# First norm's shift folded into the bias of the pointwise convolution, its scale applied by VectorE, and a new load order for conditioning and weights

### What does this kernel compute?

```python
c_act = jax.nn.silu(c)
for i in range(DEPTH):                       # DEPTH = 2
    mod = c_act @ ada_w[i] + ada_b[i]        # [1024] @ [1024, 6144]
    sh_m, sc_m, g_m, sh_f, sc_f, g_f = jnp.split(mod, N_ADA, axis=-1)
    h = modulate(rms_norm(x, norm_mix_g[i]), sh_m, sc_m)   # norm * (1 + sc) + sh
    ...                                      # layer 0: conformer_conv, layer 1: pooling
    x = x + (1.0 + g_m)[:, None, :] * y
    h = modulate(rms_norm(x, norm_ffn_g[i]), sh_f, sc_f)
    y = swiglu_ffn(h, ffn_w_gate[i], ffn_w_up[i], ffn_w_down[i])
    x = x + (1.0 + g_f)[:, None, :] * y
return rms_norm(x, final_g)

def conformer_conv(h, w1, b1, w_dw, b_dw, ln_g, ln_b, w2, b2):
    u = h @ w1 + b1                          # 1024 -> 2048
    a, g = jnp.split(u, 2, axis=-1)
    u = a * jax.nn.sigmoid(g)
    ...                                      # causal depthwise conv, width 31
    u = jax.nn.silu(layer_norm(u, ln_g, ln_b))
    return u @ w2 + b2
```

### What was edited?

- The multiply on VectorE and the activation on ScalarE for `sc` of the first norm become one VectorE instruction, x times scale times the reciprocal root, which writes the bf16 input of `pw1` itself. The shift is left out of it.
- In its place the product of the shift with `w1` is added to the bias: a new step `bw b` for each of the 4 blocks of `w1` (32 matmuls of one column, then a VectorE add into `B1E`), ahead of the first `pw1` that uses the block.
- `mods 2` and `3` (the scale) are loaded and multiplied first, `mods 0` and `1` (the shift) after the first tile's norm. x of tile 1 is issued when `ada 1` has landed, not `ada 3`.
- `w1` blocks 0, 1 and 2 have buffers of their own, block 3 takes that of block 1; `w2` half 0 is loaded once `pw1` of chunk 1 is done.
- `ada 10` is issued ahead of `w2` half 1 and the first SwiGLU weights; `mods 10` and `11` move from k = 1 and 2 to k = 2 and 4 of the next stage.
- The stores of the last tile are issued for each chunk of channels.

```diff
@@ -131,18 +131,19 @@
 def first_order():
 
 
-    out = [("mods", 0)] + sq("a1", 0) + [("mods", 1), ("st", "a1", 0), ("rt", "a1", 0), ("rc", "a1", 0), ("mods", 2), ("mods", 3),
-                                         ("der", 0, "mix")] + [("sc", "a1", 0, c) for c in range(NCH)]
+    out = sq("a1", 0) + [("st", "a1", 0), ("rt", "a1", 0), ("rc", "a1", 0), ("mods", 2), ("mods", 3), ("der", 0, "mix")]
+    out += [("sc", "a1", 0, c) for c in range(NCH)]
     for j in TILES:
         steps = [("pw1", oc, j) for oc in range(4)]
         for oc in range(4 if j == 0 else 0):
             steps.insert(2 * oc + 1, ("mask", oc))
-        if j + 1 < NTL:
+        if j == 0:
+            nxt = sq("a1", 1) + norm("a1", 1)
+            steps = [("mods", 0), ("mods", 1), ("der", 0, "sh"), ("bw", 0)] + steps[:4] + [("bw", 1)] + steps[4:]
+            out += steps[:8] + nxt[:9] + steps[8:11] + nxt[9:11] + steps[11:] + nxt[11:]
+        elif j + 1 < NTL:
             nxt = sq("a1", j + 1) + norm("a1", j + 1)
-            if j == 0:
-                out += steps[:4] + nxt[:9] + steps[4:6] + nxt[9:11] + steps[6:] + nxt[11:]
-            else:
-                out += nxt[:8] + steps[:1] + nxt[8:11] + steps[1:2] + nxt[11:14] + steps[2:3] + nxt[14:17] + steps[3:] + nxt[17:]
+            out += nxt[:8] + steps[:1] + nxt[8:11] + steps[1:2] + nxt[11:14] + steps[2:3] + nxt[14:17] + steps[3:] + nxt[17:]
         else:
...
@@ -156,11 +157,11 @@
     for i in range(4, 9):
         after[1 + 4 * (i - 4)] += [("mods", i), ("ada", i + 1)]
     after[5].append(("der", 0, "gm"))
-    after[11].append(("w2", 0))
     for i, t in enumerate([("xb", j, c) for j in TILES for c in range(NCH)]):
         after[8 + i // 4].append(t)
     out += [("cm", c, q) for c in range(2) for q in range(4)]
     for i, (oc, j) in enumerate(base):
+        out += [("bw", oc // 2)] if j == 0 and oc % 2 == 0 else []
         out += [("pw1", oc, j)] + ([("mask", oc)] if j == 0 else []) + after[i]
     return out + [("conv", NCH - 1, g) for g in range(NG)]
 
@@ -168,7 +169,7 @@
 def order():
 
     out = first_order()
-    out += sq("a3", 0) + [("mods", 9), ("der", 0, "ffn"), ("w2", 1), ("wt", 0, 0), ("ada", 10)]
+    out += sq("a3", 0) + [("mods", 9), ("der", 0, "ffn"), ("ada", 10), ("w2", 1), ("wt", 0, 0)]
     units = [(0, 0, j) for j in TILES]
     for k in range(NTL + 3):
         tracks = []
@@ -179,8 +180,9 @@
             tracks.append((lnorm(k), 0.3 if k > 1 else 0, 0.95))
...
-        if k in (1, 2):
-            out += [("mods", 9 + k), ("ada", 10 + k)] + ([("der", 0, "gf")] if k == 2 else [])
+        if k in (2, 4):
+            n = 9 + k // 2
+            out += [("mods", n), ("ada", n + 1)] + ([("der", 0, "gf")] if k == 4 else [])
         if k == 4:
             tracks.append(([("wt", 0, 1)], 0, 1))
...
@@ -298,11 +303,11 @@
         SQ_BYTES = NCH * 416 * 2
         HA_off = carve(NCH * NT * 2)
         HA = view(HA_off, [NCH, NT], BF16)
-        ADA4 = [view(HA_off + i * NCH * ADA_BLK * 2, [NCH, ADA_BLK], BF16) for i in range(4)]
         SQF = view(HA_off + SLOT, [NCH, 416], BF16)
         MEAN = view(HA_off + SLOT + SQ_BYTES, [416], F32)
         R_off = carve(2 * SLOT + 320)
-        W1 = [view(R_off + i * NCH * 512 * 2, [NCH, 512], BF16) for i in range(2)]
+        W1_off = [R_off, R_off + NCH * 512 * 2, UV_off + 6 * NT * 2, R_off + NCH * 512 * 2]
+        W1 = [view(o, [NCH, 512], BF16) for o in W1_off]
         W2 = view(R_off, [NCH, D], BF16)
         SQA = view(R_off + NCH * D * 2, [NCH, 416], BF16)
         CM_off = R_off + NCH * D * 2
...
         ADA = view(ADA_off, [NCH, ADA_BLK], BF16)
+        ADA4 = [view(o, [NCH, ADA_BLK], BF16) for o in (UV_off + 4 * NT * 2, ADA_off, HA_off, HA_off + NCH * ADA_BLK * 2)]
         HM = view(ADA_off, [NCH, 416], BF16)
         Z_off = carve(2 * NF * 416 * 2)
...
@@ -484,7 +497,7 @@
                 e.dma_start(out=PVS, in_=pv_d).then_inc(d_pv, 16)
                 for j in TILES:
                     if j == 1:
-                        e.wait_ge(d_ada4[3], 16)
+                        e.wait_ge(d_ada4[1], 16)
                     if j in (2, 3):
...
@@ -497,14 +510,15 @@
                 for j in TILES:
                     b0, nb = blocks("fin", j)
                     a = PH * (b0 - HB)
-                    e.wait_ge(dve_y.sem, dve_y.at["y", j, NCH - 1])
-                    if j == 0:
+                    if j in (0, NTL - 1):
                         for c in range(NCH):
+                            e.wait_ge(dve_y.sem, dve_y.at["y", j, c])
                             e.dma_start(out=y_d[:, c, a:a + PH * nb].rearrange("p (s b) -> p s b", s=PH),
                                         in_=xv("fin", j, c)).then_inc(d_y, 16)
                     else:
+                        e.wait_ge(dve_y.sem, dve_y.at["y", j, NCH - 1])
                         e.dma_start(out=y_d[:, :, a:a + PH * nb], in_=X[:, :, PH * b0:PH * (b0 + nb)]).then_inc(d_y, 16)
-                e.wait_ge(d_y, 16 * (NTL - 1 + NCH))
+                e.wait_ge(d_y, 16 * (NTL - 2 + 2 * NCH))
 
             @block.gpsimd
             def _(e):
@@ -514,17 +528,19 @@
                     if i < 4:
                         e.dma_start(out=ADA4[i], in_=src).then_inc(d_ada4[i], 16)
                         return
-                    if i > 4:
+                    if i == 4:
+                        e.wait_ge(pe_mod.sem, pe_mod.at["mods", 1])
+                    else:
                         e.wait_ge(pe_mod.sem, pe_mod.at["mods", i - 1])
                     e.dma_start(out=ADA, in_=src).then_inc(d_ada, 16)
 
                 def w1(b):
-                    if b >= 2:
-                        e.wait_ge(pe_pw1.sem, pe_pw1.at["pw1", 2 * b - 3, NTL - 1])
-                    e.dma_start(out=W1[b % 2], in_=w1_d[b].rearrange("p (k c) -> p k c", k=NCH)).then_inc(d_w1[b], 16)
+                    if b == 3:
+                        e.wait_ge(pe_pw1.sem, pe_pw1.at["pw1", 3, NTL - 1])
+                    e.dma_start(out=W1[b], in_=w1_d[b].rearrange("p (k c) -> p k c", k=NCH)).then_inc(d_w1[b], 16)
 
                 def w2(h):
-                    e.wait_ge(pe_pw1.sem, pe_pw1.at["pw1", 5 + 2 * h, NTL - 1])
+                    e.wait_ge(pe_pw1.sem, pe_pw1.at["pw1", 7 if h else 1, NTL - 1])
                     if h == 1:
                         e.wait_ge(d_v[(NCH - 1) % 3], 16 * NG * ((NCH - 1) // 3 + 1))
                     a = NCH // 2
@@ -558,19 +574,20 @@
                     e.dma_start(out=d[:, :nf, :],
                                 in_=wd_d[L, :, f0 * D:(f0 + nf) * D].rearrange("p (f c) -> p f c", f=nf)).then_inc(d_rg[2][s], 16)
 
+                ada(2)
+                ada(3)
+                e.wait_ge(d_x[0], 16)
+                w1(0)
                 ada(0)
                 ada(1)
-                e.wait_ge(d_x[0], 16)
-                ada(2)
-                ada(3)
-                w1(0)
                 e.wait_ge(d_x[1], 16)
                 w1(1)
                 e.wait_ge(d_x[NTL - 1], 16)
                 e.dma_start(out=WV, in_=wv_d.rearrange("p (a r) -> p a r", r=PH)).then_inc(d_wv, 16)
+                w1(2)
                 ada(4)
-                w1(2)
                 w1(3)
+                w2(0)
                 for s in ALL:
                     if s[0] == "ada":
                         ada(s[1])
...
@@ -646,9 +663,22 @@
                                          CACT[:, kc:kc + 1], start=kc == 0, stop=kc == NCH - 1)
                     m.then_inc(pe_mod.sem, 1)
 
+                def shift_bias(s):
+                    b = s[1]
+                    e.wait_ge(d_w1[b], 16)
+                    e.wait_ge(dve_der.sem, dve_der.at[0, "sh"])
+                    one_free(s)
+                    for jj in range(4):
+                        for kc in range(NCH):
+                            m = e.matmul(PSB[1][:, jj:jj + 1], W1[b][:, kc, jj * 128:(jj + 1) * 128], SHB[:, kc:kc + 1],
+                                         start=kc == 0, stop=kc == NCH - 1)
+                    m.then_inc(pe_bw.sem, 1)
+
                 def stat(s):
                     _, k, j = s
                     n = ncols(k, j)
+                    if (k, j) == ("a1", 0):
+                        e.wait_ge(dve_const.sem, 4)
                     zero_free(s)
                     if k == "a3":
...
@@ -673,7 +703,7 @@
                     pa, pg = pair_banks(s)
                     for kc in range(NCH):
                         if oc == 0:
-                            e.wait_ge(act_tb.sem, act_tb.at["sc", "a1", j, kc])
+                            e.wait_ge(dve_h.sem, dve_h.at["sc", "a1", j, kc])
                         e.matmul(pa[:, :n], w[:, kc, jj * 128:(jj + 1) * 128], HA[:, kc, a:a + n],
                                  start=kc == 0, stop=kc == NCH - 1)
...
                     sh = mod_vec(L, 0 if mix else 3)
                     e.wait_ge(dve_tb.sem, dve_tb.at[s])
-                    a = PH * TB0[j]
                     src = cols(TB[TBS_I[s] % 2], n)
```

(75 more changed lines are left out.)

### Where does the old version spend its time?

The page is one execution under the profiler, slowest core; times in us unless marked ns, Lnnn a source line. Parts: engine busy times, 40 slices in busy tenths (PEclk is TensorE's granted clock), DMA queues, the critical chain, the costliest instruction groups (busy, mean ns, idle before and its releaser), DMA issues.

```text
span 1589.4 us, 23338 instructions; the slowest of 8 cores (1559.1 to 1589.4 us)
## 1 busy us (share of the span) xinstructions
PE 1351.8 (85%) x8104; PEld 727.8 (46%) x8104; DVE 783.6 (49%) x1248; ACT 540.1 (34%) x940; POOL 39.9 (3%) x73
## 2 busy tenths in 40 slices
PE   1588899446779999999999987788999999999884
PEld 0233465223335555555554444445555555554441
DVE  0244455237675543444444455667544444444476
ACT  1465247436754311111111166776311111111242
POOL 0000000000000000000000000000000000000000
PEclk9867789768889999999999998889999999999997
DMA  8920767656001362643404100000830303000033
GB/s 151 222 49 3 131 106 135 115 99 106 1 1 18 64 107 54 99 94 60 81 1 80 25 1 1 1 1 1 159 80 1 60 1 60 1 1 1 1 84 129
DMA packets 53472, 94.83 MB, mean 60 GB/s; under 512 B 11632, under 2 KB 45552, under 8 KB 46448
## 3 DMA queue, kind: packets, MB, share of 16 engines
q0 software_dynamic: 17104, 67.69, 24.9%
q1 hardware_dynamic: 36256, 25.64, 6.2%
HBM read 144.11 MB, written 8.39 MB: 96 GB/s over the span
## 4 chain that ended last, share of the span: by engine, by line
PE 66%; DVE 10%; DMA 9%; issue 8%; ACT 6%; SPq 1%; DVEq 0%; ACTq 0%; POOL 0%; POOLq 0%
PE ps L720 18%; PE ps L731 18%; PE ps L746 15%; DMA sb<-adaw 4%; DVE sb L1073 4%; PE ps L680 3%; PE ps L677 3%; DMA sb<-x 2%; PE ps L692 2%; PE ps L661 2%; DVE sb L1021 2%; PE ps L706 2%; ACT sb L882 1%; DMA sb<-w 1%; ACT sb L838 1%
## 5 line engine op out<-in xcount | busy, mean ns | idle before, releaser
L746 PE MATMUL ps<-sb 128*128 128x416 bf16 (+2 forms) x1760 | 354.7, 339 | 38.3 <-DVE sb L1073 38.1
L1073 DVE SCALAR_TENSOR_TENSOR sb<-ps,sb 128x416 f32<-128x416 f32 (+2 forms) x560 | 351.7, 640 | 50.2 <-PE ps L746 17.9
L720 PE MATMUL ps<-sb 128*128 128x416 bf16 (+2 forms) x1760 | 362.5, 348 | 0.0
L731 PE MATMUL ps<-sb 128*128 128x416 bf16 (+2 forms) x1760 | 350.7, 340 | 0.0
L912 ACT ACTIVATE sb<-ps 128x416 f32<-128x416 f32 (+2 forms) x220 | 112.5, 511 | 680.7 <-PE ps L720 680.3
L1067 DVE TENSOR_TENSOR sb<-ps,sb 128x416 bf16<-128x416 f32 (+2 forms) x220 | 128.7, 585 | 428.3 <-PE ps L731 422.3
L746 PEld LDWEIGHTS ps<-sb 128*128 128x128 bf16 x1760 | 166.5, 97 | 186.1 <-issue 63.3
L720 PEld LDWEIGHTS ps<-sb 128*128 128x128 bf16 x1760 | 171.5, 98 | 147.2 <-issue 14.7
L731 PEld LDWEIGHTS ps<-sb 128*128 128x128 bf16 x1760 | 168.4, 96 | 143.8 <-issue 1.7
L838 ACT ACTIVATE sb<-sb 128x416 bf16<-128x416 f32 (+5 forms) x240 | 119.9, 535 | 71.9 <-DVE sb L1073 49.9
L882 ACT ACTIVATE sb<-sb 128x416 bf16<-128x416 f32 (+3 forms) x160 | 113.1, 730 | 74.2 <-DVE sb L1021 74.1
(11 more groups left out here) (60 smaller groups left out, 696.2 us busy)
## 6 DMA issues: line engine op xcount, KB each, us to landing
sb<-adaw POOLq DMA_DIRECT2D x24, 1024.0 KB, 10.2
sb<-wg POOLq DMA_DIRECT2D x8, 1024.0 KB, 10.1
sb<-wu POOLq DMA_DIRECT2D x8, 1024.0 KB, 16.3
sb<-wd POOLq DMA_DIRECT2D x8, 1024.0 KB, 21.8
sb<-x SPq DMA_DIRECT2D x4, 1664.0 KB, 13.1
y<-sb SPq DMA_DIRECT2D x4, 1664.0 KB, 6.6
sb<-w POOLq DMA_DIRECT2D x6, 1024.0 KB, 11.5
sb<-sb SPq DMA_DIRECT2D x64, 65.5 KB, 3.5
```

What stands on the lines that cost most here:

```text
L720: m = e.matmul(cols(pair_banks(s)[0], n), ring[slot_of(L, p)][0][:, kc, fi * 128:(fi + 1) * 128], uv(k, j, kc), start=kc == 0, stop=kc == ...
L731: m = e.matmul(cols(pair_banks(s)[1], n), ring[slot_of(L, p)][1][:, kc, fi * 128:(fi + 1) * 128], uv(k, j, kc), start=kc == 0, stop=kc == ...
L746: m = e.matmul(out_bank(s)[:, :n], ring[slot_of(L, p)][2][:, fi, do * 128:(do + 1) * 128], z[:, fi, :n], start=fi == 0, stop=fi == nf - 1)
L1073: e.scalar_tensor_tensor(xv(k, j, c), cols(out_bank(s), n), gate, xv(k, j, c), ALU.mult, ALU.add).then_inc(dve_x.sem, 1)
```

### How fast was the old version?

| | before |
|---|---|
| time, median of 3 runs (lowest to highest) | 1578.12 us (1576.49 to 1579.12) |
| the profiled execution's own time | 1590.95 us |
| its span, slowest core (all cores) | 1589.4 us (1559.1 to 1589.4) |
| TensorE (PE) busy | 1351.8 us, 85% of the span |
| VectorE (DVE) busy | 783.6 us, 49% |
| ScalarE (ACT) busy | 540.1 us, 34% |
| weight and conditioning queue (GpSimd) | 67.69 MB |

### What was predicted before the run?

Where the change acts, TensorE was taken to wait for norm chunks, w1's third block and a conditioning block, not to be the limit. Gains of 34.5 us less about 6 gave near 29 us: 1549 us, range 1538 to 1562.

### Did it help?

Faster: a run takes 1.1% less time than it did.

| | before | after |
|---|---|---|
| time, median of 8 runs each | 1577.72 us | 1559.22 us |
| ratio, 95% interval | | 0.9892 [0.9859, 0.9925] |
| the profiled execution's own time | 1590.95 us | 1567.85 us |
| its span, slowest core (median of the 8 cores) | 1589.4 us (1570.9) | 1566.1 us (1546.9) |
| TensorE (PE) busy | 1351.8 us | 1346.7 us |

The kernel became 18.5 us faster, 1.1%. Medians of times are over all executions of a kernel, while ratios, and values called medians over its counted executions, leave out the slow ones: those more than 1.5% above the kernel's fastest (one of the eight before, at 1726.34 us) or with a whole die of four cores over 1% longer at a lower clock.

What follows compares the result with a forecast made beforehand.

Steps and rivals of the forecast that it cites:

- the fold: First norm: one VectorE instruction per chunk, ScalarE free for squares and sigmoids; a tile takes 16.5 to 17.5 us.
- the last store: End of the kernel: the 6.6 us store begins by chunks while chunks before it are still computed; gains 2.5 us.
- the early third block of w1: First product: the 5.05 us wait for this block goes; gains 4 us, the rest going to VectorE's convolution matrices.
- the conditioning block: Before pw2: the 31.28 us wait goes, but pw2 starts near 329, not 341.96 us, 13 us earlier.
- the start: Before the first tiles: waiting for a third load ahead of x of tile 1 and pw1 costs 1 to 2 us.
- the three distances: First part: three tile distances at the shorter 16.5 to 17.5 us per tile give 15 us.
- the sums behind the squares: Before pw2: after tile 1's squares end at 326.0 us, the sums over channels need some 3 us more.
- The one-column products: On TensorE's path: four blocks of one-column matmuls, about 1 us each, cost 3 us.

Runs made afterwards that it cites:

- the three experiments without this part: The kernel before with one part alone: conditioning block 10 issued earlier (1572.12 us), the norm in one VectorE instruction (1558.11 us), third w1 block loaded early (1578.85 us).
- the three others with it: The changed kernel with convolution matrices built earlier (1556.37 us), the start's load order put back (1550.87 us), or the products of the shift left out (1550.99 us).
- the first experiments: The first four follow-up runs, timed beside executions of the kernel before with median 1583.93 us; their ratios were 0.9937, 0.9849, 0.9989 and 0.982.

### Why was the prediction right, and which of its terms were off?

The kernel went from 1577.72 to 1559.22 us (ratio 0.9892, 95% interval 0.9859 to 0.9925). The prediction was 1549 us in a range of 1538 to 1562, with 0.95 for faster: direction and range held, and the gain of 18.5 us was smaller than the 29 forecast. The main cause is shown: the norm's scale and reciprocal root in one VectorE instruction, with the ScalarE activation gone. Put alone into the kernel before, with its old loads and the shift left out, it gave 1558.11 us (ratio 0.9849, interval 0.9809 to 0.9888), 19.3 us on the span of the median core: by itself it is as fast as the whole change. (Ratios are to the kernel before as timed beside each kernel, spans are those of the profiled executions.) The reordered conditioning load alone gave 1572.12 us (0.9937), 8.3 us on that span. Two other parts of the change, the products of the shift with w1 and the new load order of the start, took back about 9.5 us of this. That the range held is in part luck: the fold gave more than it was priced at and the last store too, the early third block of w1 and the conditioning block gave less, and the start cost more. Four of the eight executions lie above the range's end of 1562 us.

- **TensorE waits in the first part, and the fold ends it: right, and under-sized.** The prediction gave a tile 16.5 to 17.5 us and the three distances 15 us. Measured were 14.5 us a tile, against 20.2 to 20.6 on core 0 and 22.3 on the slowest core before, and the first convolution matmul came 20.4 us earlier with this part alone. Two things were missing. VectorE's chunks come ahead of TensorE except for the last two of each tile (waits of 0.87 and 0.23 us). And with no longer wait left the gate half runs at the upper clock level (2.4 GHz), 1.57 us for 8 matmuls of 416 columns, where it took 2.7 to 3.0 us after each wait before.
- **The early third block of w1 is worth 4 us: wrong.** Moved alone, with the loads of block 3 and the first half of w2 behind it, it left the time where it was (ratio 0.9989, interval 0.9956 to 1.0022); the first convolution matmul came 4.3 us earlier and the last 1.8. The wait of 5 us had hidden VectorE's 11.3 us of convolution matrices. I named the matrices and charged them 1 us.
- **The conditioning wait of 31.28 us gives 13 us, since the squares of tile 1 set the next limit: right in mechanism, too large.** With this load reordered alone the median core started its first pw2 8.2 us earlier, and the distance from the last convolution matmul to it fell from 42.2 to 46.1 us to 32.1 us on one core, as forecast, and only to 38.6 to 39.9 us on seven. The term of some 3 us for the sums behind the squares held: pw2 starts 2.5 us after the squares of tile 1 end there, and 2.9 us after them in the changed kernel (302.30 and 305.18 us). What was missing is a wait ahead of it. The load of this block is now issued before the last copies of the convolution's output have landed, where the old order let GpSimd wait for them first, and on those seven cores the last square of tile 0 waits 6.05 to 7.91 us for a copy. With the old order no core of three traces waits over 0.95 us there. The changed kernel has this wait on three of its eight cores (6.0 to 8.0 us).
- **The last store in chunks gives 2.5 us: under-sized, if anything.** From the last down product to the end the median core needs 14.1 us instead of 18.3, 4.2 less; the three experiments without this part need 18.2 to 19.2, the three others with it 14.2 to 14.4. No run changed this part alone.
- **The one-column products cost 3 us: right as first counted, but with a side effect that I missed.** Without them the median span was 4.0 us shorter and the time 1550.99 us. Their matmuls last 0.9 to 1.0 us each. The bias add of the third block, 0.15 us long, stands behind the 11.30 us of matrices on VectorE; ScalarE idles 12.13 us until it comes (about 9 of them after the product that it works on had ended, at 148.28 us), with the convolution's outputs behind it, and TensorE waits 5.99 us. The Trainium skill, Perfetto Trace Analysis, section "Per-engine timelines", calls ScalarE and VectorE strictly first in, first out; this trace agrees.
- **The new load order of the start costs 1 to 2 us: right in mechanism, wrong in size.** With the old order put back, the kernel took 1550.87 us (ratio to before 0.9805, interval 0.9773 to 0.9837) and the median core was 5.5 us shorter. The prediction named the third load ahead of x of tile 1, but for the size I looked only at the first product, which starts 2.9 us later. X of tile 1 waits for the third load of three and not the second, w1 block 1 is issued after that x, and pw1 of chunk 2 starts at 73.2 us instead of 67.6. Every later tile follows it.

By medians of the cores the parts add up to 19.3 and 8.3 us gained, 5.5 and 4.0 lost, and 4.2 gained at the end: 22.3 us, against 24.0 measured on the median core; that they agree so well is partly chance, since each is one execution. Over several executions, against the kernel before as timed beside the first experiments, the median core gained 22.3 us by the fold, 8.7 by the conditioning load and 24.2 by the whole change, and lost 5.5 and 4.2 by the start and the products. The slowest core gained 18.5 us in the timed runs. Most of the difference lies in the four executions of eight at 1563.3 to 1569.1 us, in each of which the core with the lowest mean clock had 0.924 to 0.934, and not 0.938 to 0.943 as in the other four. What starts these is open. Moving the matrices into gaps of the last tile removed the 5.99 us wait but left the span nearly as it was (1547.1 against 1546.9 us, and 1544.5 against 1546.8 over several executions): on six of the eight cores a wait of 5.6 to 8.8 us for the convolution's input copies took its place, and the copy wait ahead of pw2 stood on seven cores and not on three. So taking that wait away alone does not bring back what the change lost.

### What carries over to other kernels?

Price a small instruction by what stands before it in its engine's order and by who waits for it, not by its length: an add of 0.15 us behind an 11.30 us block ended an idle time of 12.13 us on ScalarE and one of 5.99 on TensorE. Where a load order is changed, follow the later loads issued behind the moved one, tile by tile, not only the first user; and where a load moves ahead of a wait for copies, look for who needs those copies (6 to 8 us on ScalarE here). A wait that goes is worth what the next limit leaves of it: here 8.2 us of 31.28, and of 5 us 1.8 at the end of the stage and nothing that the timed runs show.

### What did the runs show of the hardware?

The granted clock of TensorE (a share of 2.4 GHz) has stretches of 0.81 beside its two levels of 1.2 and 2.4 GHz, on a pair of neighbouring cores and for more than 100 us at a time. Busy time and clock (PEclk, the third number from the right) by stretch, the changed kernel, core 2 and then core 1:

```profile
440.00:480.00 40.00, 39.95 (x189) 19.56 (x188) 22.24 (x36) 17.77 (x29) 1.59 (x3) 0.81 0.00 1
480.00:520.00 40.00, 40.00 (x189) 19.90 (x188) 21.52 (x34) 12.11 (x18) 0.00 (x0) 0.81 0.49 80
520.00:560.00 40.00, 40.00 (x221) 20.91 (x219) 14.30 (x25) 4.08 (x8) 2.13 (x4) 0.81 0.32 50
```

```profile
440.00:480.00 40.00, 38.04 (x210) 19.49 (x208) 26.63 (x44) 19.76 (x32) 1.60 (x3) 1.00 0.41 80
480.00:520.00 40.00, 40.00 (x227) 21.67 (x226) 18.56 (x31) 5.51 (x11) 0.00 (x0) 1.00 0.01 1
520.00:560.00 40.00, 40.00 (x282) 22.32 (x280) 17.10 (x30) 4.66 (x9) 2.66 (x5) 1.00 0.74 132
```

Core 3 shows 0.81 with core 2, the other six cores 0.96 to 1.00 from 480 to 560 us. In the kernel before cores 2 and 3 had 0.69 to 0.83 from 80 to 240 us, where the others had 0.79 to 1.00; with w1 loaded early alone it was cores 0 and 1. The Trainium skill, TensorE: Matmul & The Clock Gate, section "Seeing it yourself", tells of a current limit that takes a whole die to 13/16 of the clock (0.81) while three or more of its cores run dense matmuls. The level agrees with these traces; in them the rest does not: two cores of a die had it while the other two had not, and from 600 us to 840 us TensorE is busy for at least 37 of every 40 us on all eight cores of the changed kernel, at a granted clock of 1.00.

Copies between two places of SBUF were waited for 6 to 8 us where a 1 MB weight load was issued while they were under way. With the conditioning load issued after the last copies, the last square waited at most 0.95 us for them on the 24 cores of three traces; with it issued before, 5.9 us or more on 30 of the 40 cores of five traces. Why ten cores escape, and what in the copies' path is slowed, is open.
